# Gate, up-projections, convolution branch and layer norm reordered, second heads' scalings spread over the first attention

### What does this kernel compute?

```python
def prepare(h, l, P, rope):
    cq, ckv, kpe, conv_in, gq, gk, gv, gate_logits = split_cols(h @ P['w_in'][l])
    q = (rms_norm(cq, P['mla_q_norm'][l]) @ P['mla_w_uq'][l]).reshape(b, n, MLA_HEADS, MLA_QK)
    kv = (rms_norm(ckv, P['mla_kv_norm'][l]) @ P['mla_w_ukv'][l]).reshape(b, n, MLA_HEADS, MLA_NOPE + MLA_V)
    ...  # rms_norm of every head part with a gain, rotary positions on latent tokens
def conformer_conv(u, l, P):
    a, gt = jnp.split(u, 2, axis=-1)
    y = depthwise_conv(a * jax.nn.sigmoid(gt), P['conv_w'][l], P['conv_b'][l])
    return jax.nn.silu(layer_norm(y, P['conv_ln_g'][l], P['conv_ln_b'][l])) @ P['conv_w_o'][l]
def mix(...):
    o_mla = block_attention(...) @ P['mla_w_o'][l]
    o_gqa = block_attention(...) @ P['gqa_w_o'][l]
    o_conv = conformer_conv(conv_in, l, P)
    g = jax.nn.sigmoid(gate_logits).reshape(b, n, N_BRANCH, D_MODEL)
    return (g[..., 0, :] * o_mla + g[..., 1, :] * o_conv + g[..., 2, :] * o_gqa) @ P['w_out'][l]
```

### What does the change do?

On TensorE both halves of the gate are projected before the `cT` and `cvb` transposes, and the up-projections come before the `zT` transposes. ScalarE follows that order; its root for the compressed rows (`csq`) now stands behind the sigmoids of the first gate half, its root for the gqa statistics (`st`) behind those of the second, and SiLU behind the copies of the up-projections. VectorE does the layer norm ahead of the gqa scalings. Its scalings of the mla heads become a generator that yields after each operation or pair of operations. One step of it runs after each row tile of the gqa attention (in layer 1 two after every second tile), and what is left runs before the mla attention. The layer norm's output, the rotary temporaries, `kpe` and `stat` get other places in SBUF. GpSimd's first modulation bias loads wait for the mla statistics instead of the mla scalings.

```diff
 # tensor
                 for t in range(T):
                     project("b3", t, GH * GD)
-                for t in range(T):
-                    project("g10", t, HALF, key=(l, "g", 1, 0, t))
+                for hf in range(2):
+                    for t in range(T):
+                        project(f"g1{hf}", t, HALF, key=(l, "g", 1, hf, t))
                 pe.wait_ge(s["cn"], 1)
...
-                for t in range(T):
-                    project("g11", t, HALF, key=(l, "g", 1, 1, t))
-                for t in range(T):
-                    bank.wait_read(pe, (l, "cvb", t))
-                for c in range(4):
-                    transposes((l, "zT", c), [(ybuf[:, t, c * P:(c + 1) * P], t * P) for t in range(T)])
...
                         product((l, "ukv", t, hf), [cT[:, 2, t * P:(t + 1) * P]], [ukv[:, hf * HALF:(hf + 1) * HALF]], HALF)
+
+                for t in range(T):
+                    bank.wait_read(pe, (l, "cvb", t))
+                for c in range(4):
+                    transposes((l, "zT", c), [(yln[:, t, c * P:(c + 1) * P], t * P) for t in range(T)])
 # scalar
-                act.wait_ge(s["csq"], 3)
-                act.activation(cstat[:], cstat[:], ACT.Sqrt).then_inc(s["csq"], 1)
-                act.wait_ge(s["st"], 1)
-                act.activation(stat[:, :, 0:HEAD_A], stat[:, :, 0:HEAD_A], ACT.Sqrt).then_inc(s["st"], 1)
...
                 conv_gate(0)
+                act.wait_ge(s["csq"], 3)
+                act.activation(cstat[:], cstat[:], ACT.Sqrt).then_inc(s["csq"], 1)
                 for c in range(3):
...
+                conv_gate(1)
+                act.wait_ge(s["st"], 1)
+                act.activation(stat[:, :, 0:HEAD_A], stat[:, :, 0:HEAD_A], ACT.Sqrt).then_inc(s["st"], 1)
+
                 act.wait_ge(s["lnv"], 1)
                 act.activation(mv[:, 0:T, 1:2], mv[:, 0:T, 1:2], ACT.Sqrt).then_inc(s["lns"], 1)
-                conv_gate(1)
-                for c in range(4):
-                    key = (l, "zT", c)
...
                 for t in range(NT):
...
+                for c in range(4):
+                    key = (l, "zT", c)
...
 # vector
-                dve.wait_ge(s["st"], 2)
-                step(dve.reciprocal(stat[:, :, 0:HEAD_A], stat[:, :, 0:HEAD_A]))
-                for t in range(NT):
-                    gains(parts_a, t)
-                dve.sem_inc(s["nrm"], 1)
-
-
                 for t in range(T):
                     bank.wait_full(dve, (l, "cvb", t))
                     ins = dve.bn_stats(bnst[:, t, 0:6], pb((l, "cvb", t))[:])
...
+                dve.wait_ge(s["st"], 2)
+                step(dve.reciprocal(stat[:, :, 0:HEAD_A], stat[:, :, 0:HEAD_A]))
+                for t in range(NT):
+                    for _ in gains(parts_a, t):
+                        pass
+                dve.sem_inc(s["nrm"], 1)
 
                 statistics(parts_b)
...
+                conv_branch(0, range(T))
+                conv_branch(1, range(T))
                 dve.wait_ge(s["st"], 4)
                 step(dve.reciprocal(stat[:, :, HEAD_A:35], stat[:, :, HEAD_A:35]))
-                for t in range(NT):
-                    gains(parts_b, t)
-                    if t < T:
-                        conv_branch(0, [t])
-                dve.sem_inc(s["nrm"], 1)
-                conv_branch(1, range(T))
+                dve.wait_ge(s["nrm"], 2)
...
+                def second_gains():
+
+                    for t in range(NT):
+                        yield from gains(parts_b, t)
+                    dve.sem_inc(s["nrm"], 1)
+
+                U, beside = attn_units(l), second_gains()
                 for kind in ("gqa", "mla"):
                     d = QK if kind == "mla" else GD
+                    if kind == "mla":
+                        for _ in beside:
+                            pass
...
                             bank.read(TS(o_tm[:, t, h * VD:(h + 1) * VD], pb(key)[:, 0:VD], rinv[:, i % 4:i % 4 + 1], None, ALU.mult), key)
+                            if kind == "gqa":
+                                next(beside, None)
+                                if l and i % 2:
+                                    next(beside, None)
```

More of the change, by code:

```diff
@@ L157, in backbone @@
         headT = sb("headT", o, [2, 2, NT * P])
+        yln = sb("yln", o, [NT, CC])
         htile = sb("htile", o, [2, D]); o += 2048
@@ L182, in backbone @@
         colg = small("colg", [3])
+        crows_at = o
         crows = small("crows", [CC])
@@ L235, in backbone @@
         chosen = [(xg0[:], yg0[:]), (xg1[:], yg1[:]), (xg2[:], yg2[:]), (xg[:], yg[:])]
+        ropb = sb("ropb", m0 + D, [4, 128])
         ropt = sb("ropt", m0 + 4 * W_CQKV + 1024 + 2048 + 2048 + 256, [4, 256])
-        kpe = sb("kpe", m0 + 4 * W_CQKV + 1024 + 2048 + 2048 + 1280, [NT, ROPE])
-        stat = sb("stat", m0 + 4 * W_CQKV + 1024 + 2048 + 2048, [NT, 35])
+        kpe = sb("kpe", crows_at, [NT, ROPE])
+        stat = sb("stat", crows_at + NT * ROPE, [NT, 35])
         bnst = sb("bnst", m0 + 4 * W_CQKV + 1024 + 2048 + 2048 + 144, [NT, 8])
@@ L351, in plan_layer @@
                 bank.plan((l, "b3", t), lo)
-            for t in range(T):
-                bank.plan((l, "g", 1, 0, t), lo)
+            for hf in range(2):
+                for t in range(T):
+                    bank.plan((l, "g", 1, hf, t), lo)
             for c in range(3):
@@ L357, in plan_layer @@
                 bank.plan((l, "cvb", t), hi)
-            for t in range(T):
-                bank.plan((l, "g", 1, 1, t), lo)
             for c in range(4):
@@ L975, in _ @@
                     bank.read(act.activation(cT[:, c, 0:n], pb(key)[:, 0:n], ACT.Identity, scale=colg[:, c:c + 1]), key)
+                conv_gate(1)
+                act.wait_ge(s["st"], 1)
+                act.activation(stat[:, :, 0:HEAD_A], stat[:, :, 0:HEAD_A], ACT.Sqrt).then_inc(s["st"], 1)
                 act.wait_ge(s["lnv"], 1)
                 act.activation(mv[:, 0:T, 1:2], mv[:, 0:T, 1:2], ACT.Sqrt).then_inc(s["lns"], 1)
-                conv_gate(1)
-                for c in range(4):
-                    key = (l, "zT", c)
-                    bank.wait_full(act, key)
-                    bank.read(act.activation(zT[:, c, 0:T * P], pb(key)[:, 0:T * P], ACT.Silu, scale=convc[:, c, CW + 1:CW + 2],
-                                             bias=convc[:, c, CW + 2:CW + 3]), key)
                 for t in range(NT):
@@ L994, in _ @@
                         bank.read(act.activation(v_tm[:, t, 4 * hf * VD:4 * (hf + 1) * VD].rearrange("p (h d) -> p h d", h=4), kv[:, :, NOPE:NOPE + VD], ACT.Copy), key)
+                for c in range(4):
+                    key = (l, "zT", c)
+                    bank.wait_full(act, key)
+                    bank.read(act.activation(zT[:, c, 0:T * P], pb(key)[:, 0:T * P], ACT.Silu, scale=convc[:, c, CW + 1:CW + 2],
+                                             bias=convc[:, c, CW + 2:CW + 3]), key)
                 act.wait_ge(s["st"], 3)
@@ L1372, in gains @@
                                 ins = TT(dst, dst, qkg[:, g:g + d].unsqueeze(1).to_broadcast([P, hs, d]), ALU.mult)
-                        step(ins)
+                            step(ins)
+                            yield
                     if t >= LT:
-                        return ins
+                        return
                     for x, c0, c1, g, d, dst, f, r in parts(t):
@@ L1385, in gains @@
                                   .to_broadcast([P, hs, 2, f]) for k in range(2))
-                        tt = [ropt[:, k, 0:hs * 2 * f].rearrange("p (h a f) -> p h a f", a=2, f=f) for k in range(4)]
+                        tt = [(ropb if parts is parts_b else ropt)[:, k, 0:hs * 2 * f].rearrange("p (h a f) -> p h a f", a=2, f=f) for k in range(4)]
                         TT(tt[0], x1, cs, ALU.mult)
-                        TT(tt[1], x2, sn, ALU.mult)
+                        step(TT(tt[1], x2, sn, ALU.mult))
+                        yield
                         TT(tt[2], x2, cs, ALU.mult)
                         step(TT(tt[3], x1, sn, ALU.mult))
+                        yield
                         TT(x1, tt[0], tt[1], ALU.subtract)
-                        ins = TT(x2, tt[2], tt[3], ALU.add)
-                        step(ins)
+                        step(TT(x2, tt[2], tt[3], ALU.add))
+                        yield
                 def conv_branch(hf, tiles):
@@ L1426, in _ @@
                     key = (l, "cvb", t)
-                    bank.read(TS(ybuf[:, t, :], pb(key)[:], mv[:, t, 0:1], mv[:, t, 1:2], ALU.subtract, ALU.mult), key)
+                    bank.read(TS(yln[:, t, :], pb(key)[:], mv[:, t, 0:1], mv[:, t, 1:2], ALU.subtract, ALU.mult), key)
+                dve.wait_ge(s["st"], 2)
[4 more added lines that the diff above has]
+                dve.sem_inc(s["nrm"], 1)
                 statistics(parts_b)
@@ L1431, in _ @@
                 TS(stat[:, :, 27:35], stat[:, :, 27:35], 1.0 / ROPE, EPS, ALU.mult, ALU.add).then_inc(s["st"], 1)
```

(16 more changed lines are left out.)

### Where does the old version spend its time?

How to read it: one execution, slowest core, us unless ns; L and a number is a source line. 1 busy time by engine, 2 the same in 40 slices (tenths; PEclk the granted TensorE clock), 3 DMA queues, 4 the chain that set the end, 5 groups by cost and what they waited for, 6 DMA issues and landing times.

```text
span 1744.3 us, 17568 instructions
## 1 busy us (share of the span) xinstructions
PE 1531.8 (88%) x6601; PEld 779.9 (45%) x6601; DVE 612.8 (35%) x1556; ACT 344.7 (20%) x716; POOL 108.5 (6%) x186
## 2 busy tenths in 40 slices
PE   2499979999999999478998794999799995999998
PEld 0246434567744444423443231554366444444443
DVE  0308976455511113400011005697443114212112
ACT  1112023246500011111111111124254011111110
POOL 3000000230000000210000011000300000000000
PEclk9799989899999999579999896999899996999999
DMA  9313112695003044459889985234740457599995
GB/s 329 144 48 127 48 49 97 243 355 226 25 20 133 12 176 184 176 185 398 341 317 395 396 322 189 97 128 143 286 151 32 144 215 255 190 380 392 397 392 201
DMA packets 155420, 363.56 MB, mean 208 GB/s; under 512 B 7072, under 2 KB 11552, under 8 KB 155344
## 3 DMA queue, kind: packets, MB, share of 16 engines
q1 hardware_dynamic: 139632, 318.69, 49.5%
q0 software_dynamic: 12400, 32.80, 5.3%
q10 hardware_dynamic: 3312, 11.03, 1.6%
HBM read 345.07 MB, written 17.42 MB: 208 GB/s over the span
## 4 chain that ended last, share of the span: by engine, by line
PE 35%; DMA 8%; DVE 8%; SPq 4%; issue 1%; ACT 0%; POOL 0%; DVEq 0%; POOLq 0%; ACTq 0%
PE bank L735 16%; PE bank L551 12%; DMA slab<-in_moe_w_up 7%; SPq L439 4%; DVE cv L1316 3%; PE bank L545 2%; PE bank L775 1%; PE bank L770 1%; PE bank L532 1%; PE bank L704 0%; DMA y_d<-yg 0%; DVE tmp L1361 0%; DMA yg<-y_d,rowY 0%; PE bank L827 0%; DVE hh L1656 0%
## 5 line engine op out<-in xcount | busy, mean ns | idle before, releaser
L551 PE MATMUL bank<-slab,hT 128*128 128x512 f32 (+2 forms) x1312 | 536.5, 567 | 4.6 <-ACT hT L872 3.1
L551 PEld LDWEIGHTS bank<-slab,hT 128*128 128x128 f32 x1312 | 249.8, 191 | 278.0 <-issue 268.4
L735 PE MATMUL bank<-slab,xgT 128*64 128x512 f32 x1216 | 283.8, 625 | 34.0 <-DMA slab<-in_moe_w_up 22.6
L735 PEld LDWEIGHTS bank<-slab,xgT 128*64 128x64 f32 x1216 | 101.8, 144 | 212.2 <-issue 212.2
L735 PE MATMUL bank<-slab,hhT 128*64 128x512 f32 x608 | 134.7, 595 | 1.4
L1316 DVE SCALAR_TENSOR_TENSOR cv<-ypad,convc,cv 128x512 f32<-128x512 f32 (+1 forms) x240 | 127.2, 609 | 0.0
L551 PE MATMUL bank<-headT 64*128 64x512 f32 (+3 forms) x192 | 92.3, 564 | 11.6 <-DVE headT L1453 8.4
L1478 DVE TENSOR_TENSOR tmp<-bank,sgt 128x512 f32<-128x512 f32 x24 | 16.6, 692 | 220.7 <-ACT sgt L1046 220.7
L532 PE MATMUL bank<-slab,sT 128*2 128x256 f32 x768 | 54.7, 448 | 31.9 <-DMA slab<-in_w_mod 28.1
L735 PEld LDWEIGHTS bank<-slab,hhT 128*64 128x64 f32 x608 | 46.7, 137 | 76.6 <-issue 72.9
L1656 DVE TENSOR_TENSOR hh<-bank,sg 128x512 f32<-128x512 f32 x11 | 7.6, 692 | 186.8 <-PE bank L735 186.8
(11 more groups left out here) (293 smaller groups left out, 1469.2 us busy)
## 6 DMA issues: line engine op xcount, KB each, us to landing
slab<-in_moe_w_gate SPq DMA_DIRECT2D x32, 2048.0 KB, 21.1
slab<-in_moe_w_up SPq DMA_DIRECT2D x32, 2048.0 KB, 19.6
slab<-in_moe_w_down SPq DMA_DIRECT2D x32, 2048.0 KB, 19.2
slab<-in_w_mod SPq DMA_DIRECT2D x24, 2048.0 KB, 9.3
slab<-in_w_in SPq DMA_DIRECT2D x18, 2048.0 KB, 8.4
y_d<-normg POOLq DMA_DIRECT2D x1, 8192.0 KB, 29.3
slab<-in_w_out SPq DMA_DIRECT2D x4, 2048.0 KB, 9.9
y_d<-yg ACTq DMA_DIRECT2D x11, 512.0 KB, 6.3
```

Of the source, the lines that this page charges most:

```text
L551: mm = pe.matmul(pb(key)[0:rows, c:c + n], lhs[k], rhs[k], start=k == 0, stop=k == len(lhs) - 1)
L735: mm = pe.matmul(out[v * CAP:(v + 1) * CAP, :], lhs[:, k, v * CAP:(v + 1) * CAP], cols(slab[slots[v]], k), start=k == 0, stop=k == n - 1)
```

### How long did it take before?

| what | before |
|---|---|
| median of three runs | 1740.66 us (1736.45 to 1743.26) |
| the profiled execution's own time | 1746.09 us |
| its span | 1744.3 us |
| TensorE busy | 1531.8 us, 88% of the span |
| VectorE busy | 612.8 us, 35% |
| ScalarE busy | 344.7 us, 20% |
| mean granted TensorE clock | 0.936 |

### What was predicted before the run?

TensorE was taken as nearly always busy, with only its gaps between gate and first attention to gain. Gains of 2.7, 1.5 and 2.3 us less 1.5 us gave net 5 us: 1736 us, range 1727 to 1744.

### Faster or slower?

Change in run time: +0.22%.

The changed kernel took 1743.76 us (median of 20 runs, 1739.97 to 1748.88) against 1740.36 us of the kernel before (20 runs beside it). The ratio is 1.0022, 95% interval 1.0012 to 1.0031: a little slower. Repeated later, it was 1744.74 us against 1737.5 us, ratio 1.0034 (1.0019 to 1.0048). A ratio and its interval come from all the runs of both kernels, so they differ a little from the quotient of the medians. The first trace alone would mislead: its profiled execution took 1742.47 us, near the median of its kernel, while the trace of before had been an unlucky one (1746.09 us). So both kernels were traced a second time.

What follows compares the result with a forecast made beforehand.

Steps and rivals of the forecast that it cites:

- layer 1, modulation product: Product behind layer 1's shorter gap before the first attention: 3.6 us instead of 5.95, 2.3 us more gained.
- scalings inside the attention: First attentions: some 0.8 us more VectorE work per tile, mostly hidden; 1.5 us charged for both layers.
- VectorE idles some 11 and some 5 us in layer 1: Before layer 1's attention: VectorE idles 11 us for the compressed rows' root, 5 until `cvb` comes behind `g11`.
- SiLU is exposed, about 3 us in each layer: TensorE behind the up-projections: new wait for SiLU, 1.93 us plus a table load, about 3 us per layer.
- Layer 0 gains 2.7 us: Layer 0, gate to first attention: 9.75 us of waiting less 7 us of new gaps, 2.7 us gained.
- the 9.75 us wait: Layer 0: TensorE stands 9.75 us, as `cvb` transposes need banks ScalarE empties only behind the gqa statistics' root.
- Layer 1 gains 1.5 us: Layer 1, gate to first attention: gaps of 7.5 us less 6 us of new ones, 1.5 us gained.
- The strongest way to a slower kernel: Two first attentions: delayed row maxima add 0.3 us to each of 48 tiles, 14 us, about 1750 us; slower 0.14.

### Why was the prediction wrong?

It forecast 1736 us, 5 us faster; measured were 1743.76 us, 0.22% slower (0.34% in the repeat). The time lay inside the stated range, the direction was wrong. Two causes together made the outcome:

- **The reordering took back most of what it freed.** In layer 1, 12.5 us of scalings left VectorE's way to the first attention. But ScalarE's root for the compressed rows now stood behind the last gate tile (VectorE idle 11.13 us), and the layer norm, put first, waited for transposes behind the second gate half (4.69 us). The stage became 0.45 us shorter. Two repairs of the changed kernel show what binds. With VectorE's queue filled again (both of ScalarE's roots early, the gqa scalings back ahead of the layer norm) it took 1736.2 us (ratio to the kernel before 0.9991). With SiLU and its transposes moved amid the up-projections instead, so that TensorE has work meanwhile, it took 1743.4 us (1.0021). With both it took 1728.2 us (0.9937). So VectorE's queue is the limit of the changed kernel, and the gap at SiLU the next one behind it.
- **A low clock took more than was left.** A 0.74 us reciprocal in front of the attention's first copy lengthened TensorE's wait before the first scores of layer 0 from 0.73 to 1.36 us, and the granted clock then fell to 0.72 and 0.68 in the second 12 us of that attention in the two traces. The attention took 96.1 us; in one of two traces of the kernel before it took 90.75, in the other, with the same fall, 95.54. With that reciprocal moved behind the first row tile it took 91.19 us and the kernel 1738.2 us, ratio 0.9990.

The sum, in us gained, from the means of two traces of each kernel:

| part | forecast | measured |
|---|---|---|
| layer 0, up to the first scores | 2.7 | 1.5 |
| layer 1, up to the first scores | 1.5 | 0.45 |
| layer 1, modulation product (measured: the whole first attention) | 2.3 | 0.0 |
| scalings inside the attention: layer 0's first attention | -1.5 for both layers | -2.9 |
| the same: layer 1's mla attention | | -1.8 |
| together | 5.0 | -2.8 |

Step by step:

- *VectorE idles some 11 and some 5 us in layer 1, and is ready for the attention about a microsecond before its old time.* The idle times are right, 11.13 and 4.69 us. It was ready 0.5 us sooner.
- *SiLU is exposed, about 3 us in each layer.* Right in size, 3.41 and 3.43 us, but priced as a gap alone. In the first trace of the changed kernel the 32 matmuls behind it took 16.69 and 15.48 us where 13.9 us is the full speed: another 2.8 and 1.6 us.
- *Layer 0 gains 2.7 us: the 9.75 us wait goes, 7 us of new gaps come.* The gaps were sized well, though the forecast named only some 4 to 5 us of the 7: 1.32 us for a bank, 3.41 for SiLU, 1.58 for VectorE and 0.63 more before the first scores are 6.94 us in the first trace. The gain was 0.4 to 2.7 us over the four pairs of traces. The clock behind the gaps was put at nothing, on both sides: 2.8 us behind SiLU, and some 1.3 us won back where the twelve transposes behind the old wait had run slowly (2.8 us for twelve, where sixteen take 1.91 now).
- *Layer 1 gains 1.5 us, and 2.3 us more by a modulation product at 3.6 us.* This step failed. The gaps before were 8.84 us and not 7.5, as a wait of 1.33 us for banks had been left out; the new ones were 6.75 us (0.18, 3.43 and 3.14), near the 6 us charged. That leaves 2.1 us, of which the low clock behind SiLU took 1.6, so the stage gave 0.45 us. The gqa scalings, as single steps that each wait for the one before, took 16.2 us instead of 14.0 us on VectorE, which the forecast had left out too. The product took 4.83 us. It doesn't follow the gap in front: with the spread scalings alone it took 5.32 us behind a wait of 1.31 us, with both repairs 3.64 us behind the same wait. What it and the two matmuls ahead of it (1.29 instead of 2.07 us) saved is lost again in the same attention: TensorE waits 1.39 us where it had waited 0.21, and 1.16 us where it had been 0.49, as VectorE's copy and its last output scaling (1288.26 us) now stand behind single scaling steps. The attention's length stayed at 66.4 us.
- *The scalings inside the attention cost 1.5 us for both layers.* This is the step that turned the direction: layer 0's first attention and layer 1's mla attention together took 4.7 us more. The work of the scalings is hidden, as said, but the instructions around them open gaps at the two ends: 1.36 us in front, with up to 4.9 us of clock behind it, and 1.16 instead of 0.49 us at the end of layer 1's first attention, behind which the clock was 0.62 for 9 us and the mla attention took 1.8 us more. Luck has a part in that last fall: of seven traces with the 1.16 us gap three show none.
- *The strongest way to a slower kernel, the scalings delaying the row maxima.* It had the right place and the wrong mechanism. With the spread scalings as the only change the kernel was 0.16% faster than before, and with all of them still inside it layer 0's first attention took 91.19 us once the wait in front of it was short again.

The Trainium skill, "TensorE: Matmul & The Clock Gate" (section "What's actually happening"), says that the clock is at one of two levels, 2.4 or 1.2 GHz, and that the moment of a change moves from run to run. The traces agree: means of 0.62 to 0.89 over 7 to 12 us are what a mix of the two gives, and the same kernel had the fall in one trace and not in the other.

What stays open: why 0.6 us more of waiting decides it. The fall was there in six of six traces with the 1.36 us wait (two of the changed kernel, one with the spread scalings alone, one for each repair and one with both), mildest with VectorE's queue filled, where the attention took 94.4 us. It was absent in the one trace with the reciprocal moved and the wait back at 0.73 us, whose kernel's twelve times all lie within 5 us. And it was there in one of two traces of the kernel before, whose wait is 0.73 us too. So the longer wait makes the fall the rule, and the short one doesn't exclude it.

### What carries over to other kernels?

When work is taken from a queue's critical stretch, look at what the same edit puts in front of the rest of that queue: a root behind a tile that TensorE finishes 9 us later can eat all of it. Where two engines take turns in setting the end of a stage, moving one of them can show nothing (1743.4 us with the SiLU step alone), moving the other only half (1736.2 us with VectorE's queue alone) and moving both all of it (1728.2 us), so test the pair. And keep even short instructions out of the last step before a stage of small matmuls: here 0.74 us cost over six times its length.

### What was not expected of the hardware?

- A gap of 3.4 us in TensorE was followed by 7 to 8 us at a granted clock of 0.62 to 0.80 in all four such places of the two traces of the changed kernel; with VectorE's queue filled, layer 1 had the same 3.43 us gap and no loss (13.97 us for the 32 matmuls), while layer 0 had 3.41 us and 22.53 us for the 48 matmuls behind it, where 20.76 is the full speed.
- Much of the scatter of the kernel before is one fall of the clock: two traces that differ by 7.3 us of span differ by 4.8 us in a single stage, 12 us of which ran at 0.70.
- Waiting for each VectorE instruction costs a little over 0.1 us each: the gqa scalings' 128x128 product is followed by the next start after 0.32 us (1193.53 to 1193.85) where it had been 0.21 us (1176.00 to 1176.21) without a wait between them. The Trainium skill, "VectorE: DVE Perf Modes" (section "The DRAIN you can't avoid"), reports eight copies as equally fast with a semaphore after each and with one behind the last; here, for shorter operations that each wait for the one before, it isn't free, and the measurement decides.
